# Sample values product in fp32r from split parts, ScalarE's split behind the exponentials, and the residual ahead of a chunk's split

### What does this kernel compute?

```python
def dilated_branch_sample(q, k_all, v_all, window, dil, slopes):
    ...
    s = jnp.einsum('bqhd,bqkhd->bhqk', q, kg) * (SWA_HD ** -0.5)
    s = s - slopes[:, None, None] * (dil * steps).astype(F32)
    s = jnp.where(valid, s, -jnp.inf)
    lse = jax.nn.logsumexp(s, axis=-1)
    o = jnp.einsum('bhqk,bqkhd->bqhd', jnp.exp(s - lse[..., None]), vg)
    return o, lse.transpose(0, 2, 1)
...
    h = x + jnp.concatenate([o_a, o_b], axis=-1) @ w_out
    f, conv_new = conv_ffn(rms_norm(h, g_ffn_norm), conv_s0, w_up, w_conv, b_conv, w_down)
```

### Which lines change?

For the sample's tokens, the cached values are split: ScalarE copies them to `VH` in fp32r (`values_high`, right behind the head's exponentials), VectorE subtracts (`values_low`) into `VL`. The turned probabilities get a high part (ScalarE) and a low part (VectorE, `probs_low`), side by side as 8 stationary columns. TensorE multiplies the 8 columns by `VH`, and the 4 high ones by `VL`, 14 fp32r matmuls of 128 columns in place of 7 FP32 ones. The two groups of four rows are added by the matmul that turns the mixed rows (`SUMS` in place of the identity), and a small product with `TWICE` lays the sums of exponentials on 8 partitions. `VH` lies where the convolution's constants lay, so these are loaded once the last head's product is done. On VectorE, the first residuals now stand ahead of both halves of the split of chunk `UP_C + 1`, where they stood between them.

```diff
@@ turn_probs, TensorE
-                pe.wait_ge(pt_read, 4 * h)
+                pe.wait_ge(pt_read, 3 * h)
+                pe.wait_ge(ps_low, h)
+
+            pe.matmul(M1[0:2 * NQ, N - 1:N], TWICE, SM[0:NQ, 28:29], start=True, stop=True, skip_group_check=True)
@@ mix_values, TensorE
-            pe.wait_ge(v_old_in, 16 * (h + 1))
+            pe.wait_ge(vo_low, h + 1)
+            pe.wait_ge(ps_low, h + 1)
...
-            out = T1[0:NQ, 2 * P:3 * P]
+            out = T1[0:2 * NQ, 2 * P:3 * P]
             for j in range(KB):
-                pe.matmul(out, PTS[:, j, :], VO[:, j * HD:(j + 1) * HD], start=j == 0, stop=False)
-            pe.matmul(out, PTS[0:NT, KB, :], VTO[:, :], start=False, stop=True).then_inc(pv_done, 1)
+                v = slice(j * HD, (j + 1) * HD)
+                pe.matmul(out, PTS[:, j, :], VH[:, v], start=j == 0, stop=j == KB - 1, skip_group_check=True)
+                pe.matmul(out[0:NQ, :], PTS[:, j, 0:NQ], VL[:, v], start=False, stop=False, skip_group_check=True)
+            pe.matmul(out[0:NQ, :], PTO[:, :], VTO[:, :], start=False, stop=True, skip_group_check=True).then_inc(pv_done, 1)
@@ turn_mixed, TensorE
-            turn(T1[:, 3 * P + PQ:3 * P + NT], MROW[0:NQ, 1, :], NQ).then_inc(m_turned, 1)
+            pe.matmul(T1[:, 3 * P + PQ:3 * P + NT], MROW[0:2 * NQ, 1, :], SUMS, start=True, stop=True, skip_group_check=True).then_inc(m_turned, 1)
@@ ScalarE
+        def values_high(h):
+
+            act.wait_ge(v_old_in, 16 * (h + 1))
+            if h:
+                act.wait_ge(pv_done, h)
+            act.activation(VH[:, :], VO[:, :], ACT.Copy).then_inc(vo_high, 1)
@@ ScalarE's order, heads and last head
             exps(h - 1)
+            values_high(h - 1)
             turn_out(UNIT0 + h - 1)
...
         exps(HEADS - 1)
+        values_high(HEADS - 1)
         turn_out(UNIT0 + HEADS - 1)
         probs_out(HEADS - 1)
@@ VectorE
-            dve.wait_ge(exp_done, 2 * h + 2)
-            dve.reciprocal(SM[0:NQ, 29:30], SM[0:NQ, 28:29]).then_inc(inv_done, 1)
+
+        def values_low(h):
+
+            dve.wait_ge(vo_high, h + 1)
+            dve.tensor_tensor(VL[:, :], VO[:, :], VH[:, :].bitcast(F32), ALU.subtract).then_inc(vo_low, 1)
+
+        def probs_low(h):
+
+            first = (1 + NBLK) * PQ
+            dve.wait_ge(ps_high, h + 1)
+            dve.wait_ge(pt_read, 3 * (h + 1))
+            dve.reciprocal(SM[0:2 * NQ, 29:30], M1[0:2 * NQ, N - 1:N]).then_inc(inv_done, 1)
+            dve.tensor_tensor(PTS[:, :, NQ:2 * NQ], M1[:, first:first + KB * NQ].rearrange("p (b q) -> p b q", b=KB), PTS[:, :, 0:NQ].bitcast(F32), ALU.subtract).then_inc(ps_low, 1)
@@ VectorE's order, last head
         softmax_in(HEADS - 1)
+        values_low(HEADS - 1)
         for n in split_at(OUT_C - 1) + split_at(OUT_C):
             lo(n)
         softmax_out(HEADS - 1)
+        probs_low(HEADS - 1)
@@ VectorE, chunk UP_C + 1
-        def first_panels():
-            residual(0)
-            residual(1)
-            ffn_in(0)
-            residual(2)
-            ffn_in_low(0)
-            ffn_in(1)
-        lo(UP_C + 1, first_panels)
+        residual(0)
+        residual(1)
+        ffn_in(0)
+        residual(2)
+        ffn_in_low(0)
+        ffn_in(1)
+        lo(UP_C + 1)
@@ GpSimd
-        pool.wait_ge(qt_done, 2)
-        alone()
-        for dst, name in ((WC[:, :, :], "w_conv"), (BC[:, :], "b_conv"), (CIN[:, :, :], "conv_in")):
-            pool.dma_start(dst, A[name]).then_inc(conv_in, 16)
...
+        pool.wait_ge(pv_done, HEADS)
+        alone()
+        for dst, name in ((WC[:, :, :], "w_conv"), (BC[:, :], "b_conv"), (CIN[:, :, :], "conv_in")):
+            pool.dma_start(dst, A[name]).then_inc(conv_in, 16)
```

More of the change, by code:

```diff
@@ L174 @@
 CONSTANTS = (("tri", 112), ("own_sums", 216), ("own_groups", 8), ("own_causal", 72), ("ident", 128), ("row_masks", 8),
-             ("g_ffn", 16), ("g_gla", 8))
+             ("g_ffn", 16), ("g_gla", 8), ("sample_sums", 8), ("sample_twice", 8))
 class Order:
@@ L232, in build @@
     KO, s = place("cache_k", [P, NOLD], s)
+    VL, _ = place("cache_v_low", [P, KB * HD], s, F32R)
     VO, s = place("cache_v", [P, KB * HD], s)
@@ L238, in build @@
     PTP, s = place("probs_t", [BLK, 1 + NBLK, PQ], s)
-    PTS, s = place("probs_sample_t", [P, KB + 1, NQ], s)
+    PTS, s = place("probs_sample_t", [P, KB, 2 * NQ], s, F32R)
+    PTO, s = place("probs_sample_own_t", [NT, NQ], s)
     MROW, s = place("mixed_rows", [PQ, 2, HD], s)
@@ L245, in build @@
     assert r <= o_q
+    VH, r = place("cache_v_high", [P, KB * HD], o_q, F32R)
+    assert r <= o
     WC, r = place("w_conv", [P, 3, 2 * FT], o_q)
@@ L326, in build @@
     IDENT, MASKS, GF, GG = NEWC[:, 0:128], NEWC[:, 128:136], NEWC[:, 136:152], NEWC[:, 152:160]
+    SUMS, TWICE = NEWC[0:2 * NQ, 160:164], NEWC[0:NQ, 168:176]
     ET, o = place("decay_total", [P, GH, 2], o)
@@ L390, in build @@
     oms_done, osqrt_done = sem("oms_done"), sem("osqrt_done")
+    vo_high, vo_low, ps_high, ps_low = [sem(n) for n in ("vo_high", "vo_low", "ps_high", "ps_low")]
     score_done, s_read, max_done, exp_done, inv_done = sem("score_done"), sem("s_read"), sem("max_done"), sem("exp_done"), sem("inv_done")
@@ L635, in mix_values @@
         def mix_values(h):
-            pe.wait_ge(pt_read, 4 * (h + 1))
+            pe.wait_ge(pt_read, 3 * (h + 1))
             pe.wait_ge(turn_read, 2 * (13 + h))
@@ L1013, in probs_out @@
             act.activation(PTP[:, 1:1 + NBLK, :], M1[0:BLK, PQ:first].rearrange("p (b q) -> p b q", b=NBLK), ACT.Copy).then_inc(pt_read, 1)
-            act.activation(PTS[:, 0:KB, :], M1[:, first:first + KB * NQ].rearrange("p (b q) -> p b q", b=KB), ACT.Copy).then_inc(pt_read, 1)
-            act.activation(PTS[0:NT, KB, :], M1[0:NT, first + KB * NQ:first + (KB + 1) * NQ], ACT.Copy).then_inc(pt_read, 1)
+            act.activation(PTS[:, :, 0:NQ], M1[:, first:first + KB * NQ].rearrange("p (b q) -> p b q", b=KB), ACT.Copy).then_inc(ps_high, 1)
+            act.activation(PTO[:, :], M1[0:NT, first + KB * NQ:first + (KB + 1) * NQ], ACT.Copy).then_inc(pt_read, 1)
+        def values_high(h):
[3 more added lines that the diff above has]
+            act.activation(VH[:, :], VO[:, :], ACT.Copy).then_inc(vo_high, 1)
         def mixed_rows(h):
@@ L1021, in mixed_rows @@
             act.activation(MROW[:, 0, :], T1[0:PQ, P:2 * P], ACT.Copy, scale=SM[0:PQ, 23:24]).then_inc(mrow_done, 1)
-            act.activation(MROW[0:NQ, 1, :], T1[0:NQ, 2 * P:3 * P], ACT.Copy, scale=SM[0:NQ, 29:30]).then_inc(mrow_done, 1)
+            act.activation(MROW[0:2 * NQ, 1, :], T1[0:2 * NQ, 2 * P:3 * P], ACT.Copy, scale=SM[0:2 * NQ, 29:30]).then_inc(mrow_done, 1)
         def mixed_high(h):
@@ L1572, in _ @@
             unit_out(12 + 2 * h, 1)
+            values_low(h - 1)
             for c in range(UNIT_C[12 + 2 * h] + 1, UNIT_C[13 + 2 * h]):
@@ L1585, in _ @@
                                       GG[:, 4 * i:4 * i + 4].unsqueeze(2).broadcast_to([P, GH, NT]), ALU.mult).then_inc(ot_read, 1)
+            probs_low(h - 1)
             unit_out(13 + 2 * h, 0)
@@ L1592, in _ @@
         softmax_out(HEADS - 2)
+        values_low(HEADS - 2)
+        probs_low(HEADS - 2)
         mixed_low(HEADS - 2)
@@ L1860, in _constants @@
         "row_masks": masks, "tri": r[:, None] > r[None, :],
-        "ident": np.eye(P),
+        "ident": np.eye(P), "sample_sums": np.concatenate([np.eye(NQ)] * 2), "sample_twice": np.concatenate([np.eye(NQ)] * 2, 1),
     }
```

### Where does the old version spend its time?

The page is one execution under the profiler, slowest core; times in us unless marked ns, Lnnn a source line. Parts: engine busy times, 40 slices in busy tenths (PEclk is TensorE's granted clock), DMA queues, the critical chain, the costliest instruction groups (busy, mean ns, idle before and its releaser), DMA issues.

```text
span 942.9 us, 13620 instructions; the slowest of 8 cores (936.8 to 942.9 us)
## 1 busy us (share of the span) xinstructions
PE 908.3 (96%) x5533; PEld 688.1 (73%) x5533; DVE 601.1 (64%) x640; ACT 547.4 (58%) x708; POOL 80.7 (9%) x132
## 2 busy tenths in 40 slices
PE   4989999999999999999999999999999999999986
PEld 4678988999889888888879756556666666666643
DVE  5885653443333243345252379999988898898886
ACT  4756643433323333334242379998888887887774
POOL 0000000000101100100101001121100100001011
PEclk9999999999999999999999999999999999999998
DMA  8699967479985246365565899999999999999993
GB/s 262 221 270 253 241 185 220 147 219 246 205 248 171 93 156 239 112 216 181 187 200 203 251 329 342 348 296 345 345 346 321 347 347 338 335 344 347 335 341 89
DMA packets 34227, 240.90 MB, mean 255 GB/s; under 512 B 5048, under 2 KB 5208, under 8 KB 8232
## 3 DMA queue, kind: packets, MB, share of 16 engines
q1 hardware_dynamic: 30692, 227.81, 76.1%
q0 software_dynamic: 3472, 12.21, 3.9%
HBM read 237.63 MB, written 19.12 MB: 272 GB/s over the span
## 4 chain that ended last, share of the span: by engine, by line
PE 77%; DMA 10%; DVE 7%; ACT 3%; issue 1%; SPq 1%; ACTq 0%; DVEq 0%
PE unit_b L514 5%; PE unit_a L514 5%; PE unit_b L515 5%; PE unit_b L516 5%; PE unit_a L515 5%; PE unit_a L516 5%; DVE w_low L1327 4%; DMA w_raw<-in_w_down 4%; DMA w_raw<-in_w_up 3%; PE unit_a L493 3%; PE unit_b L493 3%; PE unit_b L494 3%; PE unit_a L494 3%; PE unit_a L495 3%; PE unit_b L495 3%; DMA w_raw<-in_w_own 3%
## 5 line engine op out<-in xcount | busy, mean ns | idle before, releaser
L1327 DVE TENSOR_TENSOR w_low<-w_raw,w_high 128x1024 fp32r<-128x1024 f32 (+1 forms) x286 | 447.7, 1608 | 71.3 <-ACT w_high L981 71.0
L981 ACT ACTIVATE w_high<-w_raw 128x1024 fp32r<-128x1024 f32 (+1 forms) x286 | 377.9, 1362 | 185.8 <-PE unit_b L516 127.7
L514 PE MATMUL unit_a<-x_parts,w_high 128*128 128x260 f32 x400 | 114.7, 287 | 2.3 <-DVE w_low L1327 2.3
L514 PE MATMUL unit_b<-x_parts,w_high 128*128 128x258 f32 x400 | 115.3, 288 | 0.0
L515 PE MATMUL unit_a<-x_parts,w_high 128*128 128x260 f32 x400 | 113.6, 284 | 0.0
L515 PE MATMUL unit_b<-x_parts,w_high 128*128 128x258 f32 x400 | 113.5, 284 | 0.0
L516 PE MATMUL unit_a<-x_parts,w_low 128*128 128x260 f32 x400 | 113.0, 282 | 0.0
L516 PE MATMUL unit_b<-x_parts,w_low 128*128 128x258 f32 x400 | 112.3, 281 | 0.0
L1346 DVE TENSOR_TENSOR unit<-unit_b,inv_rms 128x258 f32<-128x258 f32 x27 | 11.5, 427 | 156.2 <-PE unit_b L516 156.1
L514 PEld LDWEIGHTS unit_a<-x_parts,w_high 128*128 128x128 f32 x400 | 75.6, 189 | 7.2 <-issue 5.9
L514 PEld LDWEIGHTS unit_b<-x_parts,w_high 128*128 128x128 f32 x400 | 75.2, 188 | 1.8 <-issue 1.6
(11 more groups left out here) (356 smaller groups left out, 1430.0 us busy)
## 6 DMA issues: line engine op xcount, KB each, us to landing
w_raw<-in_w_up SPq DMA_DIRECT2D x88, 1024.0 KB, 15.2
w_raw<-in_w_down SPq DMA_DIRECT2D x44, 1024.0 KB, 26.1
w_raw<-in_w_units SPq DMA_DIRECT2D x27, 1024.0 KB, 8.5
w_raw<-in_w_own SPq DMA_DIRECT2D x20, 1024.0 KB, 7.7
w_raw<-in_w_out SPq DMA_DIRECT2D x12, 1024.0 KB, 6.0
out_k_moved<-in_cache_k SPq DMA_DIRECT2D x14, 584.0 KB, 11.6
out_v_moved<-in_cache_v SPq DMA_DIRECT2D x14, 584.0 KB, 14.9
w_raw<-in_w_out_late SPq DMA_DIRECT2D x4, 1024.0 KB, 6.3
```

The source lines that it names most:

```text
L514: pe.matmul(out, WH[s][:, w], XH[:, k, t], start=k == 0, stop=False)
L981: act.activation(WH[part][:, n], RAW[slot][:, n], ACT.Copy).then_inc(hi_done, 2 // len(pieces(c)))
L1327: dve.tensor_tensor(WL[part][:, n], RAW[slot][:, n], WH[part][:, n].bitcast(F32), ALU.subtract).then_inc(lo_done, 2 // len(pieces(c)))
```

### How long did it take before?

| | before |
|---|---|
| median, lowest (us) | 945.64, 945.04 |
| profiled execution, its span (us) | 944.64, 942.9 |
| PE busy | 908.3 us, 96% |
| DVE busy, ACT busy | 601.1 us (64%), 547.4 us (58%) |
| PE busy in 280 to 400, 400 to 500 | 120.00 of 120, 100.00 of 100 |
| PE busy in 500 to 560 | 57.56 of 60 |
| PE busy in 700 to 800, DMA share, GB/s | 100.00 of 100, 1.00, 340 |

### What was predicted before the run?

TensorE was taken to bound the part of the time the change can touch. Gains of about 6 us and a last-head stall charged at 5 to 7 us cancel, giving 946 us; range 939 to 961 us.

### Did it help?

Run time stayed within half a per cent, up by 0.26%.

| | before | after |
|---|---|---|
| median of 16 runs (us) | 945.21 | 947.70 |
| ratio, 95% interval | | 1.0026 [1.0018, 1.0034] |
| span of core 0 (us) | 942.9 | 943.6 |
| PE busy, slowest core | 908.3 | 906.8 |
| DVE busy, ACT busy | 601.1, 547.4 | 609.5, 554.2 |

The changed kernel is slower by 2.5 us, within 2%. The busy times are those of the slowest core, core 0 before and core 5 after. TensorE's hardly moves; VectorE and ScalarE got 8.4 and 6.8 us of work more.

A forecast was written before the change was run, and what follows sets the result against it.

The forecast's parts named there:

- The gain of the products: Each head's value products on TensorE: 14 fp32r products at 0.06 us, 0.84 instead of 1.53 us, gain 0.7 us a head.
- The rival: Value products of each head: narrow fp32r keeps FP32's two passes, 0.22 us each, 12.4 us more, about 962 us with the stall.
- What the change adds to each head: New small product ahead of the turns in each head: about 0.1 us a head, taken off the gain.
- The total of the gains: Over eight heads 5.6 us less about 0.1 a head, plus perhaps 1 us from the residual: about 6 us.
- The residual ahead of the chunk's split: First residuals ahead of a split on VectorE: may give 1 us more.
- The stall in the last head: Values land at 543.0, their split delays the weight split; TensorE's product starts 6.7 us late; 5 to 7 us charged.
- That the transfers would take away later waits: After the last head's stall: transfers running on during it remove some later waits near the end; no separate size.

### Why was the prediction right, and where its steps missed?

The forecast was no change within 2%, with a gain per head and a loss in the last one; the time rose by 2.5 us to 947.70, 1.7 us above the 946 that was named.

**The main cause of the outcome** is the last head's split of the values, ahead of the split of two weight chunks on VectorE. The stage from the last head's scores to the feed-forward part grew by 5.3 us (21.8 to 27.05, median over the cores), where the seven heads before it gain 2.6. It adds up: 21.8 us, less 0.4 for this head's own gain and 1.1 for the residual's new place, and then 4.55 us in which TensorE waits for the split and 2.25 us of slow products behind that wait, is 27.1. With only the order of this split changed, in that head alone, so that it stands behind what others wait for, the stage took 20.65 us, no core waited for the weights' split, and the kernel took 947.91 us beside 953.62 for the change and 950.20 for the kernel before, on one chip. Half of the wait is the values' late transfer: with the values loaded earlier and the order left alone, the wait was 2.2 us on every core.

**The gain of the products: right in its size.** 14 fp32r products of 128 columns were put at 0.06 us each, in proportion to wider ones, against 1.53 us for FP32: 0.7 us a head. They follow each other after 0.058 us. With FP32 products of the high parts in place of them, and all else as changed, the seven heads took 253.9 us instead of 248.7, 0.74 us a head. The Trainium skill, TensorE: Matmul & The Clock Gate, section "Wait — 56ns, not 53.3ns?", gives 55.6 ns between starts at 128 columns on the full clock; this trace comes near it, with 58. The rival, that such narrow fp32r products keep FP32's cost, is out.

**What the change adds to each head: mis-sized.** It was taken as 0.1 us a head, for a small product that lays the sums of the exponentials out; the other additions were put at nothing. The heads gained 2.6 us in seven, 0.37 each, so the rest of the change costs 0.74 - 0.37 = 0.37 us. Two places on core 0 show as much, 0.25 and 0.15 us: the turns of the probabilities, with the small product ahead of them, went from 0.94 us (395.74 to 396.68) to 1.19 (394.74, where the products ahead end their turn, to 395.93), and the turn of the mixed rows from 0.31 us (380.51 to 380.82) to 0.46 (379.35 to 379.81); that it now also adds the two groups of rows was not priced. The total of the gains was forecast as 6 us; it was 0.37 times 8, and 1.1 for the residual: 4. These 2 us are most of what stands between the forecast, in which gains and losses cancel, and the 2.5 us measured.

**The residual ahead of the chunk's split: right.** About 1 us was forecast; with the first residuals back between the two halves of the chunk's split on VectorE, TensorE needed 8.87 us from the last value product to the first feed-forward product, instead of 7.74.

**The stall in the last head: right in its chain, off in its parts.** The step said that the values' transfer lands late, ScalarE and VectorE split them first, and TensorE's next product waits, 6.7 us. The chain is there: transfer, copy, subtraction, weight split, product. But the transfer took 8.8 us instead of 10.9, and the wait was 4.5 us on core 0 (4.55 by the median of the cores). A cost that was not in the sum made up for it: behind the wait TensorE ran at half the granted clock, 12 products at 0.43 us instead of 0.235, 2.3 us. That 4.5 and 2.3 come to 6.8, next to the 6.7 us of the forecast and within the 5 to 7 us that were charged, is luck: two misses of 2 us that cancel. On the low clock the Trainium skill, TensorE: Matmul & The Clock Gate, section "Wait — 56ns, not 53.3ns?", gives 426.7 ns between starts at 512 columns; the trace agrees, with 0.43 us.

**That the transfers would take away later waits: not borne out.** The forecast let the transfers run on through the stall and win back a part. The stages from the first feed-forward product on are as long as they were (319.65 and 66.45 us before, 320.0 and 66.15 after), so the net of 5.3 lost and 2.6 gained arrived, 2.7 in the stages and 2.5 in the time. For a gain it stays open: with the values' split behind what others wait for, TensorE was 3.75 us earlier at the feed-forward part than in the kernel before (its stages were measured on another chip), and the time fell by 2.3 us (1.6 to 3.7).

### What carries over to other kernels?

An engine with one fixed order hands each wait to all that stands behind it: when new work that depends on a transfer is put into such an order, it belongs behind whatever another engine waits for next, in the last round as well, where the neighbours in the order can be others than in the rounds before. Issue the transfer earlier if you can: here that alone halved the wait. Price an idle stretch of TensorE with what follows it: here 4.5 us of wait cost another 2.3 in slow products. And a split that makes products cheaper brings small companions (sums, turns, copies), which here took half of what the products gave.

### What did the runs show of the hardware?

- Narrow fp32r products (128 columns, 4 or 8 stationary columns) start every 0.058 us; an FP32 product of the same width leaves two records with 0.11 us each, 0.22 in all. 14 of the first in place of 7 of the second saved 0.71 us of a stretch of 3.03.
- Behind 4.5 us without products the granted clock was 0.50 from 543 to 546, though TensorE was busy all that time; behind a wait of 2.2 us it was 0.78 and 0.65 in two stretches of 3 us on core 0. It fell on six cores of eight behind that wait; on the other two it stayed at 1.00, and their last head was 1.4 us shorter.
- On two chips the same kernel took 945.21 and 950.20 us, with a granted clock near 1.00 on both, and 977.99 on a third with a lower one, so times are compared only where the kernels ran side by side.
